# A quad's attention results leave PSUM through VectorE instead of ScalarE

## The edit

`o_copy` moves from the ACT program to the DVE program. On ACT it stood ahead of `exp(G + 1)`; on DVE it stands behind `masked(G + 1)` and ahead of the fill work of the same turn. The semaphore `oe` counts the copies as before, and ACT waits for all of them once behind the last quad. The values on PE, the stores on SP and the buffers are as before.

```diff
 # scalar_program
-    def o_copy(G):
-        e.wait_ge(s.pv, G + 1)
-        e.copy(g.Ot[G % 4][:, :, 0:128], g.b3[:].rearrange("p (t j) -> p t j", j=128)).then_inc(s.oe)
-
     exp(0)
     for G in range(NQUAD):
         before, after = slot_keys(G // 12, G % 12)
-        if G:
-            o_copy(G - 1)
         if G + 1 < NQUAD:
             exp(G + 1)
         fill(before)
...
-    o_copy(NQUAD - 1)
+    e.wait_ge(s.oe, NQUAD)

 # vector_program
+    def o_copy(G):
+        e.wait_ge(s.pv, G + 1)
+        e.tensor_copy(g.Ot[G % 4][:, :, 0:128], g.b3[:].rearrange("p (t j) -> p t j", j=128)).then_inc(s.oe)
+
...
         if G + 1 < NQUAD:
             masked(G + 1)
+        if G:
+            o_copy(G - 1)
         fill(before)
         fill(after)
...
+    o_copy(NQUAD - 1)
```

More of the change, by code:

```diff
@@ L439, in build_nc @@
         s.pc = sem("act_p_copied")
-        s.oe = sem("act_o_copied")
+        s.oe = sem("dve_o_copied")
         s.mge = sem("act_merge_exp")
```

## The computation

```python
q = _rope(q_a, positions) * (ATT_HEAD_DIM ** -0.5)     # 3 groups x 4 heads
k = _rope(k_a, positions)
for g_idx, (window, dil) in enumerate(((128, 1), (512, 4), (2048, 16))):
    o_g, l_g = _dilated_window_attention(q[:, :, g_idx], k, v, dil, window // dil)
...
# in _dilated_window_attention, per block of 128 queries against 256 keys:
s = jnp.where(valid, einsum('bnidhe,bnjdhe->bndhij', qb, kk), -jnp.inf)
m = jnp.max(s, axis=-1, keepdims=True)
p = jnp.exp(s - m)
den = jnp.sum(p, axis=-1)
o = einsum('bndhij,bnjdhe->bnidhe', p, vv) / den
lse = m + jnp.log(den)
```

## The kernel as it stood

| what | value |
|---|---|
| median of 3 runs | 2526.17 us (2524.89 to 2532.71) |
| the profiled execution's own time | 2524.16 us |
| its span in the trace, slowest core | 2522.4 us |
| spans of the eight cores | 2466.4 to 2522.4 us |
| PE, DVE, ACT busy over the span | 78%, 60%, 47% |
| PE, DVE, ACT busy from 600 to 700 us | 78.19, 62.31, 64.25 us |
| granted clock from 600 to 700 us | 0.86 |
| `o_copy` on ACT (L1008) | 96 times, 56.3 us busy, 587 ns each |
| idle time of ACT before `o_copy` | 122.4 us, ended by PE's values |

### Profiler output for the unedited kernel

The page is one execution under the profiler, slowest core; times in us unless marked ns, Lnnn a source line. Parts: engine busy times, 40 slices in busy tenths (PEclk is TensorE's granted clock), DMA queues, the critical chain, the costliest instruction groups (busy, mean ns, idle before and its releaser), DMA issues.

```text
span 2522.4 us, 39035 instructions; the slowest of 8 cores (2466.4 to 2522.4 us)
## 1 busy us (share of the span) xinstructions
PE 1955.3 (78%) x10916; PEld 990.1 (39%) x10916; DVE 1520.2 (60%) x3664; ACT 1190.9 (47%) x2402; POOL 155.7 (6%) x264
## 2 busy tenths in 40 slices
PE   3877767858888378898888888888878788888874
PEld 0434444434454263443433433433333333343332
DVE  5344436645667114576775676676666676676676
ACT  2457645646676334635534534534543443443440
POOL 0000010000000000000110010010010010010010
PEclk9977788878899558999998999999999999999987
DMA  9343365575445924153153253254144245235223
GB/s 209 124 125 101 116 97 105 104 107 101 82 102 112 171 94 175 67 176 126 68 200 126 78 184 137 83 168 151 68 155 171 77 134 185 84 121 197 71 88 127
DMA packets 170894, 313.10 MB, mean 124 GB/s; under 512 B 60992, under 2 KB 112448, under 8 KB 153280
## 3 DMA queue, kind: packets, MB, share of 16 engines
q1 hardware_dynamic: 133616, 286.94, 34.7%
q0 software_dynamic: 37072, 23.66, 8.2%
HBM read 279.31 MB, written 71.70 MB: 139 GB/s over the span
## 4 chain that ended last, share of the span: by engine, by line
PE 50%; ACT 14%; DVE 13%; issue 11%; DMA 9%; SPq 2%; DVEq 1%; ACTq 0%; POOLq 0%; POOL 0%
PE pj L729 7%; PE pj L526 6%; PE pj L565 6%; PE pj L708 4%; PE pj L524 4%; ACT Pb L995 3%; DMA wst<-wbf 3%; PE pj L719 3%; DVE cacc L1339 3%; DMA od<-Ot 3%; PE pj L863 2%; PE pj L545 2%; DMA stg<-w_ada 2%; DVE u L1362 1%; PE pj L747 1%
## 5 line engine op out<-in xcount | busy, mean ns | idle before, releaser
L565 PE MATMUL pj<-wst,hT_all 128*128 128x512 bf16 x1024 | 277.3, 420 | 5.4 <-DMA wst<-w_in 4.9
L729 PE MATMUL pj<-hT,wst 128*128 128x512 bf16 x1024 | 262.9, 384 | 4.9 <-ACT gmT L1061 2.8
L524 PE MATMUL pj<-hT,wst 128*128 128x512 bf16 x1024 | 232.8, 381 | 27.5 <-ACT zmT L1041 15.2
L1298 DVE CUSTOM_DVE_ANT_0 sm<-b,mask_b 128x256 f32<-128x256 f32 (+1 forms) x384 | 128.6, 391 | 181.9 <-DMA od<-Ot 70.1
L995 ACT ACTIVATE Pb<-sm,Ot 128x256 bf16<-128x256 f32 (+1 forms) x384 | 181.4, 474 | 115.0 <-DVE Ot L1298 114.2
L526 PE MATMUL pj<-wst,hT 128*128 128x512 bf16 x768 | 197.2, 408 | 24.7 <-ACT qmT L1049 18.3
L1207 DVE TENSOR_TENSOR t<-pj,cosT 128x512 f32<-128x512 f32 x128 | 88.4, 691 | 136.7 <-PE pj L565 134.1
L719 PE MATMUL pj<-wst,mT 128*128 128x512 bf16 x512 | 133.6, 400 | 31.2 <-DVE u L1362 25.9
L1339 DVE SCALAR_TENSOR_TENSOR cacc<-xmT,convw,cacc 128x512 f32<-128x512 bf16 x192 | 144.3, 752 | 20.4 <-DVE cacc L1336 0.5
L524 PEld LDWEIGHTS pj<-hT,wst 128*128 128x128 bf16 x1024 | 97.1, 98 | 150.2 <-issue 45.1
L565 PEld LDWEIGHTS pj<-wst,hT_all 128*128 128x128 bf16 x1024 | 103.9, 107 | 120.5 <-issue 53.9
(11 more groups left out here) (198 smaller groups left out, 3740.8 us busy)
## 6 DMA issues: line engine op xcount, KB each, us to landing
wst<-wbf SPq DMA_DIRECT2D x128, 1024.0 KB, 5.4
od<-Ot SPq DMA_DIRECT2D x96, 260.0 KB, 3.7
MO<-od SPq DMA_DIRECT2D x24, 1040.0 KB, 10.6
xt<-x SPq DMA_DIRECT2D x32, 512.0 KB, 8.1
xr<-x SPq DMA_DIRECT2D x32, 512.0 KB, 8.6
y<-xr SPq DMA_DIRECT2D x32, 512.0 KB, 9.8
Vr<-vd SPq DMA_DIRECT2D x24, 512.0 KB, 9.4
wbf<-w_in POOLq DMA_DIRECT2D x11, 1024.0 KB, 12.2
```

Source lines behind the costliest of these rows:

```text
L524: m = e.matmul(ps, w[:, k, c0:c0 + 128], g.hT[:, k, :], start=k == 0, stop=k == 7)
L565: m = e.matmul(ps, g.hT_all[:, k, t * P:(t + 1) * P], w[:, k, :], start=k == 0, stop=k == 7)
L729: m = e.matmul(ps, w[:, k, j % 4 * 128:(j % 4 + 1) * 128], g.hT[:, k, :], start=k == 0, stop=k == 7)
L1298: e.tensor_tensor_reduce(g.sm[G % 2][:, jj, lo:256], g.b012[:, c0 + lo:c0 + 256], g.mask[:, lo:256], -(128.0 ** -0.5), 3.0e38, ALU.add, AL ...
```

## A guess before measuring

In the attention stages no one engine was taken as the limit; the path passes from VectorE to ScalarE to TensorE and back within each quad. The terms -9 + 7 + 1 gave 1 us less: 2525 us, range 2506 to 2548.

## Measured

Run time went up by 0.59%.

The kernel got slower. With the change it took 2544.54 us (median of 6 runs, 2541.99 to 2637.07) against 2527.23 us before (6 runs, 2523.43 to 2535.42); the ratio is 1.0059 with a 95% interval of 1.0036 to 1.0081, so about 15 us. The profiled execution took 2544.51 us; its slowest core has a span of 2542.5 us.

What follows compares the result with a forecast made beforehand.

Steps and rivals of the forecast that it cites:

- the light turns: Quads at a stage's end: the copy leaves the chain of waits, 1.5 us gained in each of 6 stages, about 9 us.
- late stores: Stores of Ot: the copy stands behind VectorE's wait for them, so two stores start later, 1 us lost.
- The middle term: Quads with two projection tiles: about 0.3 us of VectorE's copy finds no idle time, 24 of 36 counted, about 7 us lost.
- one turn of 6.04 us: A quad with two projection tiles, masked scores to masked scores; VectorE was read as having 0.22 us free before its first rope operation.
- the strongest way to a slower end: In the attention, a late store makes one wait two and all 36 full quads pay 0.4 us: about 2543 us.

Runs made afterwards that it cites:

- the short copy everywhere: The changed kernel, but from the fifth quad on VectorE's copy takes 2 of each 128 columns: 2550.00 us, ratio 1.0054 (1.0022 to 1.0085).

## Review

### Why the prediction was wrong

The forecast was no change, 2525 us with a range of 2506 to 2548; the kernel took 2544.54 us, a ratio of 1.0059 (1.0036 to 1.0081). The time lies in the range, but the kernel became slower, for which the chance given was 0.33. A turn is the stretch from one quad's masked scores to the next quad's. The sum was -9 us for the light turns, which have one projection tile or none, +7 us for the 36 turns with two, and +1 us for late stores. The first and the last term failed: the gain in the light turns measured 0.7 us, and stores held back alone cost about 8 us (-1 to 18). The middle term came close, about 9 us (0.5 to 17) with added work alone.

**The main cause.** Moving the copy out of ScalarE's idle time into VectorE's order made the turns with two projection tiles longer: on the mean core the 36 of them took 282.6 us before and 294.0 us after. With VectorE copying in these turns alone the ratio was 1.0085 (1.0053 to 1.0116); with VectorE copying in all other turns alone it was 1.0001 (0.9971 to 1.0032). In these turns two costs meet. Where VectorE was full, the copy's 0.61 us went into the turn, which rose from 5.69 to 6.29 us; the kernel before with one equally long VectorE operation added, and no copy moved, had a ratio of 1.0035 (1.0002 to 1.0068). And the copy stood behind masked scores, so stores and the value loads behind them started later; the kernel before with its stores held back in the same way, and no work added, had a ratio of 1.0033 (0.9997 to 1.0070).

**The free time of VectorE was read from the wrong turn.** The prediction took one turn of 6.04 us, with 0.22 us idle from the turn behind it, and let about 0.3 us of the copy through, in 24 turns: 7 us. That turn had been stretched by a wait of 0.26 us for a projection. In a full turn nothing is free: it is 5.69 us of back-to-back operations, and all 0.61 us come through. On the mean core 11 of the 36 turns took less than 5.75 us before, and none did after. So the term was close in size for another reason than the one given, and that is luck: about a third of the turns lose 0.6 us, about 7 us in all, and not two thirds of them 0.3 us. Idle time in a stretched turn isn't room in the others.

**The gain in the light turns didn't come.** The prediction saw the copy on the chain of waits, 0.44 us at a time, and took 9 us off. From the eighth quad of each of the stages 1 to 6 to the second quad of the next, the traces show 176.0 us in all before and 175.3 us after, 0.7 us less, and the kernel that has only these copies (and those of the first and last stages) on VectorE is no faster. The wait moved: from the eighth quad of stage 5 to the stage's end ScalarE was idle for 6.3 us and spent 2.9 us on copies before, and was idle for 10.4 us after, because the exponentials then wait for masked scores instead. Over the whole attention its wait for masked scores rose from 114.2 to 265.2 us. A short piece on the chain is worth its length only until the next chain ends.

**The late stores were named and under-priced.** The prediction gave them 1 us, and named as the strongest way to a slower end that a late store turns one wait into a second, and that the full turns all pay 0.4 us, together about 2543 us. Both things were found, and that number is within 2 us of the measured time; that it is so close is partly luck, since a full turn pays 0.6 us and far from all 36 are full. The step that failed is the weight. VectorE's wait for stores in stages 2, 4 and 5 rose from 1.5 to 6.5 us with the change, and to 6.1 us with late stores alone; that kernel's ratio of 1.0033 is about 8 us. The total of VectorE's waits for stores hid it: it was 70.1 us before and 71.4 us after on the profiled core, since the largest, in the last stage, became shorter. What the prediction didn't see is that the value loads stand in the same queue behind the store of the stage's first quad. At the start of stage 5 they began 2.7 us later against the masked scores, and the next store, behind them, took 11.35 us, much as the 11.21 us before. But before it had 11.46 us until its buffer was needed, 0.25 us to spare; after, it too began later against the masked scores, by 2.1 us instead of 1.0, and VectorE waited 1.0 us for it.

The Trainium skill, "DMA: Bandwidth & Descriptors", section "Queues, rings and completion order", says that the transfers a sequencer issues share one ring on each DMA engine, whose descriptors are taken in ring order. The traces agree as far as they go: the store behind the value loads took 11.35 us, against a median of 4.0 us for all 96 stores of the kernel after.

What stays open is the exact split. The two parts measured alone add up to 0.68%, the two-tile turns alone lost 0.85% and the change 0.59%, and every one has an interval of 0.2 to 0.4% to either side. That both parts are there is shown by the turns, in one profile of each kernel; that they add up without hiding each other isn't shown. With the full copy the turns are longer, which gives the stores more time: a copy cut to 2 of each 128 columns in the same turns waited 11.0 us for stores in stages 2, 4 and 5, the full one 3.5 us. The last stage was not taken apart; from its first to its last masked scores it took 105.3 us before and 109.0 us after on the mean core.

A rival that the times alone don't exclude is the granted clock. In the executions that the ratios come from it was 0.885 with the copies in the two-tile turns only, 0.889 with added work and 0.886 with late stores, against 0.888, 0.891 and 0.889 for the kernel before beside them. Among those executions of the kernel before, a core whose clock was 0.01 lower took 15 to 19 us longer. An estimate from that slope, at equal clock, leaves of the mean core's loss 13 of 17 us, 5 of 8 us and 4 of 9 us; with the short copy everywhere only 3 of 15 us. Whether the changes lower the clock themselves isn't shown. In the profiles of the kernels before and after the clock over the attention is 0.823 and 0.824, so it doesn't explain the longer turns there.

### What to carry to other kernels

Before work is moved from one engine to another, look at the fullest turn of the receiving engine, not at its mean share (here 60%) nor at a turn that something else has stretched, and ask what the giving engine would wait for next once it is free. Work that sat in the idle time of its engine was free; the same work behind another operation in an in-order engine may not be, even if it is short. Then follow what the moved operation releases: a store that starts 2 to 3 us later may hold back loads that share its queue, and a buffer that was free just in time becomes a wait.

### What the runs showed of the hardware

The copy of 512 f32 columns from PSUM took 687 ns on VectorE against 587 ns on ScalarE, though the next VectorE operation began 0.61 us after the copy's start. The Trainium skill, "VectorE: DVE Perf Modes", section "Specifications", says that ScalarE sits closer to PSUM. The two durations point the same way, but no run here separates the place of an engine from its pace per column.

On VectorE the length of this copy was almost all columns: with 8 columns instead of 512 it took 0.16 us, and the next operation began 0.08 us after its start.
